# Forward step reordered, and the depthwise convolution done by 64x64 quarter-array matmuls

## The diff under test

1. Convolution: a C unit is now a pair of channel blocks (ci, ci+1). Each tap takes four 64x64 matmuls of 512 columns in place of two of 128x128: rows 0-63 and 64-127 write different banks, and the output halves are exchanged so that both banks are filled by one pair. `diag` shrinks to 64 columns, and its 20 small products per head become two broadcast ones. The biases are permuted to match. A pair waits until both banks are empty.
2. The 16 Q units and 8 C pairs now lie in all 16 steps of pass1 and the even steps of pass2 (one Q or one pair each); odd steps of pass2 carry none. K comes first, in both channel blocks. In pass1 there are 12 Q units (before: 12) and 4 pairs (before: 4 single C units); in pass2 4 Q and 4 pairs (before: 4 Q and 12 single C).
3. In pass2 the order on TensorE is state product, next scores, numerators, gates, unit; on VectorE the state update comes first, the score weighting after the reciprocal, and the gate product of chunk t is formed in step t+1; on ScalarE the scaled numerator comes before the gates' activations.
4. The loads of wqk for head H+2 are issued at other steps, K half earlier.

```diff
-    units = []
-    for kind, ci in (("Q", 2), ("Q", 3), ("C", 2), ("Q", 0), ("C", 3), ("Q", 1), ("C", 0), ("C", 1)):
-        units += [(kind, ci, g) for g in range(NG)]
+    def both(kind, c0, g):
+        return [(kind, c0, g), (kind, c0 + 1, g)]
+
+    units = both("Q", 2, 0)
+    for g in range(1, NG):
+        units += both("Q", 2, g) + both("C", 2, g - 1)
+    units += both("Q", 0, 0) + both("C", 2, NG - 1)
+    for g in range(1, NG):
+        units += both("Q", 0, g)
+    for g in range(NG):
+        units += both("C", 0, g)
...
+    starts = [k for k, u in enumerate(units) if u[0] == "Q" or u[1] % 2 == 0]
+    in_step = {}
+    for i, k in enumerate(starts):
+        in_step[i if i < NT else NT + 2 * (i - NT)] = (k,) if units[k][0] == "Q" else (k, k + 1)
...
-    UNDER = {5: 1, 6: 1, 9: 1, 10: 1, 11: 1, 12: 1, 13: 1, 14: 1, 15: 1}
+    UNDER = {5: 1, 6: 1, 9: 1, 10: 1, 11: 2, 13: 1, 14: 1, 15: 2}
...
-    W_AT = (Q_LAST - NT + 1, Q_LAST - NT + 2)
+    K_LAST = unit_at[("Q", 3, NG - 1)] + 1
+    W_AT = (0, 2 * (starts.index(Q_LAST - 1) - NT) + 1)
...
-            diag = tile(st, "diag", [4, 5, 128], BF16)
+            diag = tile(st, "diag", [4, 5, 64], BF16)
...
-                if n >= 2:
-                    e.wait_ge(a_un, n - 1)
-                out = ps_unit[n % 2]
                 if kind == "Q":
+                    if n >= 2:
+                        e.wait_ge(a_un, n - 1)
+                    out = ps_unit[n % 2]
                     if H == 0:
                         e.wait_ge(a_xt, 2 * (g + 1))
                         e.wait_ge(v_xt, 2 * (g + 1))
                     mm(out, [(wqk[:, c, ci * 128:(ci + 1) * 128], xT[:, c, g * 512:(g + 1) * 512]) for c in range(8)]).then_inc(p_un, 1)
-                else:
+                elif ci % 2 == 0:
                     if k == place(H, ("C", 2, 0)):
                         e.wait_ge(v_dg, H + 1)
                         e.wait_ge(g_zero, H // NH + 1)
-                    e.wait_ge(a_un, H * NU + place(H, ("Q", ci, min(g + 1, NG - 1))) + 1)
-                    mm(out, [(diag[:, ci, j, :], qkpre[:, slot_of[ci], g * 512 + j:g * 512 + j + 512]) for j in range(5)]).then_inc(p_un, 1)
+                    e.wait_ge(a_un, n)
+                    e.wait_ge(a_un, H * NU + place(H, ("Q", ci + 1, min(g + 1, NG - 1))) + 1)
+                    for j in range(5):
+                        col = slice(g * 512 + j, g * 512 + j + 512)
+                        for oh in range(2):
+                            for ih in range(2):
+                                rows, s = slice(ih * 64, ih * 64 + 64), (oh + ih) % 2
+                                ins = e.matmul(ps_unit[ih][oh * 64:oh * 64 + 64, :], diag[rows, ci + s, j, :], qkpre[rows, s, col],
+                                               start=(j == 0), stop=(j == 4))
+                                if j == 4 and oh == 1:
+                                    ins.then_inc(p_un, 1)
...
                 for t in range(NT):
                     n = H * NT + t
                     tc_ = slice(t * 128, (t + 1) * 128)
-                    if t == 0:
-                        e.wait_ge(wog_ld, 32 * (H + 1))
-                        e.wait_ge(a_fo, 16)
-                    e.wait_ge(a_b, n_b(sq, h, True, t))
-                    mm(ps_b, [(xT[:, c, tc_], wog[:, c, :]) for c in range(8)]).then_inc(p_b, 1)
                     if t < NT - 1:
+                        m = n_pp(H, True, t)
+                        if t == 0:
+                            e.wait_ge(a_b, n_b(sq, h, True, 0))
+                        e.wait_ge(v_ks, m + 1)
+                        e.wait_ge(v_pp, m)
+                        for dc in range(2):
+                            ins = mm(ps_p[:, dc * 256:(dc + 1) * 256], [(ksc[:, m % 2, dc * 128:(dc + 1) * 128], vtok[:, t, 0:256])])
+                        ins.then_inc(p_pp, 1)
                         scores(H, t + 1)
                     e.wait_ge(v_sp, 2 * n + 2)
                     if n >= 2:
...
                     if t < NT - 1:
                         pb += [(kt[:, c, tc_], cbb[:, NT - 1 - t, c, :]) for c in range(2)]
                     mm(ps_nb[:, 0:257], pb).then_inc(p_num, 1)
-                    if t < NT - 1:
-                        m = n_pp(H, True, t)
-                        e.wait_ge(v_ks, m + 1)
-                        e.wait_ge(v_pp, m)
-                        for dc in range(2):
-                            ins = mm(ps_p[:, dc * 256:(dc + 1) * 256], [(ksc[:, m % 2, dc * 128:(dc + 1) * 128], vtok[:, t, 0:256])])
-                        ins.then_inc(p_pp, 1)
+                    if t == 0:
+                        e.wait_ge(wog_ld, 32 * (H + 1))
+                        e.wait_ge(a_fo, 16)
+                    e.wait_ge(a_b, n_b(sq, h, True, t))
+                    mm(ps_b, [(xT[:, c, tc_], wog[:, c, :]) for c in range(8)]).then_inc(p_b, 1)
                     if h + 1 < NH:
-                        unit(H + 1, NT + t)
+                        for k in in_step.get(NT + t, ()):
+                            unit(H + 1, k)
                     else:
                         u_unit(sq, NT + t)
...
+                    e.wait_ge(v_rr, n + 1)
+                    if n >= 2:
+                        e.wait_ge(v_h, n - 1)
+                    act(tmp[:, t % 2, :], ps_nb[:, 0:256], AF.Identity, scale=rr[:, t % 2, 1 - t % 2, :]).then_inc(a_tmp, 1)
                     e.wait_ge(p_b, n_b(sq, h, True, t) + 1)
                     e.wait_ge(v_g, n)
                     act(tgs[:, 0, :], ps_b[:, 0:256], AF.Tanh, scale=0.5)
                     act(tgs[:, 1, :], ps_b[:, 256:512], AF.Silu).then_inc(a_b, 1)
-                    e.wait_ge(v_rr, n + 1)
-                    if n >= 2:
-                        e.wait_ge(v_h, n - 1)
-                    act(tmp[:, t % 2, :], ps_nb[:, 0:256], AF.Identity, scale=rr[:, t % 2, 1 - t % 2, :]).then_inc(a_tmp, 1)
                     if h + 1 < NH:
-                        unit(H + 1, NT + t)
+                        for k in in_step.get(NT + t, ()):
+                            unit(H + 1, k)
...
-                for ci in range(4):
-                    cg = (0 if ci < 2 else 8) + (H % NH) * 2 + ci % 2
-                    for j in range(5):
-                        ins = e.tensor_scalar(diag[:, ci, j, :], identb[:, :], par[:, P_CW + cg * 5 + j:P_CW + cg * 5 + j + 1], None, ALU.mult)
+                for c0 in (0, 2):
+                    at = P_CW + (4 * c0 + (H % NH) * 2) * 5
+                    ins = e.tensor_tensor(diag[:, c0:c0 + 2].rearrange("p a b m -> p (a b) m"), idenths[:, :].unsqueeze(1).broadcast_to([128, 10, 64]),
+                                          par[:, at:at + 10].unsqueeze(2).broadcast_to([128, 10, 64]), ALU.mult)
                 ins.then_inc(v_dg, 1)
...
+            def gate(H, t):
+                e.wait_ge(a_b, n_b(H // NH, H % NH, True, t) + 1)
+                e.scalar_tensor_tensor(gst[:, t % 6, :], tgs[:, 0, :], 1.0, tgs[:, 1, :], ALU.add, ALU.mult).then_inc(v_g, 1)
...
                     if t < NT - 1:
-                        weigh(H, t + 1)
+                        state(H, True, t)
                     e.wait_ge(p_num, n + 1)
                     den = ps_n.rearrange("p (a b) -> p a b", a=3)[:, k2:k2 + 2, 256:257]
                     at = [GC * 2 * NH * NT + h * NT + t, (GC * 2 + 1) * NH * NT + h * NT + NT - 1 - t, (GC * 2 + 2) * NH * NT + h * NT + t]
                     a, b = at[k2:k2 + 2]
                     clv = gx.rearrange("p g h t -> p (g h t)")[:, a:b + 1:b - a].unsqueeze(2)
                     e.scalar_tensor_tensor(dd[:, k2], den, -1.0, clv, ALU.mult, ALU.max).then_inc(v_da, 1)
-                    e.wait_ge(a_b, n_b(sq, h, True, t) + 1)
-                    y_tile(H, t)
+                    if t > 0:
+                        gate(H, t - 1)
                     e.wait_ge(v_da, n + 1)
                     e.tensor_tensor(dd[:, k2], dd[:, k2], den, ALU.max).then_inc(v_db, 1)
                     e.wait_ge(v_db, n + 1)
                     e.reciprocal(rr[:, k2], dd[:, k2]).then_inc(v_rr, 1)
                     if t < NT - 1:
-                        state(H, True, t)
-                    e.scalar_tensor_tensor(gst[:, t % 6, :], tgs[:, 0, :], 1.0, tgs[:, 1, :], ALU.add, ALU.mult).then_inc(v_g, 1)
+                        weigh(H, t + 1)
+                    y_tile(H, t)
                     if t + 2 < NT - 1:
                         k_scale(H, True, t + 2)
                     e.wait_ge(a_tmp, n + 1)
```

More of the change, by code:

```diff
@@ L67, in _params @@
     p[:, P_CW:P_CW + 80] = cw.reshape(5, 16, 128).transpose(2, 1, 0).reshape(128, 80)
-    p[:, P_CB:P_CB + 16] = np.asarray(inp["conv_qk_b"][0], np.float32).reshape(16, 128).T
+    cb = np.asarray(inp["conv_qk_b"][0], np.float32).reshape(8, 2, 2, 64)
+    slots = np.stack([cb[:, 0, 0], cb[:, 1, 0], cb[:, 1, 1], cb[:, 0, 1]], 1)
+    p[:, P_CB:P_CB + 16] = slots.reshape(16, 128).T
     bm = np.asarray(inp["b_merge"][0], np.float32)
@@ L102, in build @@
```

(35 more changed lines are left out.)

## What the kernel has to compute

```python
u_a, z_a, q, k, v, o, z_b, gates, g_a, g_b = split(rms_norm(x) @ w_in)
y_a = pool_branch(u_a) * silu(z_a)
qk = silu(centred_depthwise_conv(concat([q, k]), conv_w, conv_b))    # 5 taps, per channel
# 4 heads of 256, both directions, in 16 chunks of 128 tokens:
#   state  C = keep * C + add * (k * w).T @ v         (f32)
#   h = (scores @ v + q @ C_prev) / max(|den|, ...)
h = h_fwd + h_bwd
y_b = rms_norm_per_head(h) * sigmoid(o) * silu(z_b)
out = (sigmoid(g_a) * (y_a @ w_a) + sigmoid(g_b) * (y_b @ w_b)) @ w_out
y = x + rms_norm(out)
```

## Where the time went without the edit

| what | value |
|---|---|
| median (range), 3 runs | 1802.38 us (1801.59 to 1806.03) |
| profiled execution | 1805.37 us |
| its span, slowest core (3) | 1803.5 us |
| spans of the cores | 1792.1 to 1803.5 us |
| busy PE / PEld / DVE / ACT / POOL | 94% / 50% / 48% / 41% / 27% |
| chain that ended last | PE 83%, issue 4%, DMA 4%, DVE 4%, POOL 2%, ACT 2% |
| granted TensorE clock, core 3 | 0.987 |

### Profiler output for the unedited kernel

The page is one execution under the profiler, slowest core; times in us unless marked ns, Lnnn a source line. Parts: engine busy times, 40 slices in busy tenths (PEclk is TensorE's granted clock), DMA queues, the critical chain, the costliest instruction groups (busy, mean ns, idle before and its releaser), DMA issues.

```text
span 1803.5 us, 32926 instructions; the slowest of 8 cores (1792.1 to 1803.5 us)
## 1 busy us (share of the span) xinstructions
PE 1702.0 (94%) x9714; PEld 894.1 (50%) x9714; DVE 859.1 (48%) x2199; ACT 738.7 (41%) x1640; POOL 484.6 (27%) x675
## 2 busy tenths in 40 slices
PE   4899999999999999998878999999999999999986
PEld 3455555655555444443433456555565554444432
DVE  5336758485574211113671486675846641111134
ACT  5565555555443211113444555555554431111122
POOL 4101313022122133333550031130311221343235
PEclk9999999999999999999999999999999999999999
DMA  8941614325023733424772233161230282442246
GB/s 198 174 68 37 80 19 55 37 35 94 13 38 42 87 35 36 47 24 117 246 229 39 36 40 56 27 80 20 54 60 4 41 93 32 45 47 24 24 150 223
DMA packets 215402, 126.56 MB, mean 70 GB/s; under 512 B 141888, under 2 KB 200384, under 8 KB 215232
## 3 DMA queue, kind: packets, MB, share of 16 engines
q0 software_dynamic: 124848, 52.99, 24.8%
q1 hardware_dynamic: 90384, 71.47, 15.3%
HBM read 137.57 MB, written 18.87 MB: 87 GB/s over the span
## 4 chain that ended last, share of the span: by engine, by line
PE 83%; issue 4%; DMA 4%; DVE 4%; POOL 2%; ACT 2%; SPq 0%; POOLq 0%; DVEq 0%; ACTq 0%
PE ps_u L405 34%; PE ps_b L405 22%; PE ps_n L405 14%; PE ps_p L405 6%; PE ps_s L405 5%; DMA xin<-x 3%; DVE yo L1119 1%; DMA wv<-w_in 1%; POOL rso L1279 1%; ACT L698 1%; PE ps_n L630 0%; POOL yo L1284 0%; POOL rto L1278 0%; DVE sp L1024 0%; DVE xn L909 0%
## 5 line engine op out<-in xcount | busy, mean ns | idle before, releaser
L405 PE MATMUL ps_u<-xT,wqk 128*128 128x512 bf16 x1024 | 244.8, 386 | 10.5 <-ACT qkt L698 7.1
L405 PE MATMUL ps_b<-wog,xT 128*128 128x512 bf16 x1024 | 241.9, 379 | 0.0
L1214 POOL TENSOR_SCALAR cbf<-cst,gx 128x512 bf16<-128x512 f32 x120 | 87.1, 726 | 341.1 <-DVE cst L999 313.8
L999 DVE SCALAR_TENSOR_TENSOR cst<-cst,gx,ps_p 128x512 f32<-128x512 f32 x168 | 125.5, 747 | 88.9 <-PE ps_p L405 80.0
L1260 POOL TENSOR_TENSOR mgT<-tA,tB 128x512 bf16<-128x512 f32 x64 | 80.9, 1263 | 306.4 <-DVE tB L1106 306.4
L405 PE MATMUL ps_u<-qkpre,diag 128*128 128x512 bf16 x640 | 158.4, 381 | 1.5 <-ACT qkt L698 0.8
L405 PEld LDWEIGHTS ps_b<-wog,xT 128*128 128x128 bf16 x1024 | 99.8, 98 | 119.0
L405 PEld LDWEIGHTS ps_u<-xT,wqk 128*128 128x128 bf16 x1024 | 101.0, 99 | 114.4 <-issue 19.8
L723 ACT CAST qkpre<-ps_u 128x512 bf16<-128x512 f32 x128 | 75.0, 587 | 129.2 <-PE ps_u L405 129.2
L698 ACT ACTIVATE tmp<-ps_n,rr 128x256 f32<-128x256 f32 x128 | 61.0, 476 | 158.5 <-DVE rr L1074 158.5
L405 PE MATMUL ps_n<-ybT,w 128*128 128x512 bf16 x512 | 121.0, 379 | 0.0
(11 more groups left out here) (222 smaller groups left out, 3095.7 us busy)
## 6 DMA issues: line engine op xcount, KB each, us to landing
xin<-x SPq DMA_DIRECT2D x32, 512.0 KB, 7.6
xre<-x SPq DMA_DIRECT2D x32, 512.0 KB, 4.4
y<-yo SPq DMA_DIRECT2D x32, 512.0 KB, 2.9
wqk<-w_in POOLq DMA_DIRECT2D x16, 512.0 KB, 8.5
wog<-w_in POOLq DMA_DIRECT2D x16, 512.0 KB, 8.2
w<-w_in POOLq DMA_DIRECT2D x32, 256.0 KB, 5.3
wv<-w_in POOLq DMA_DIRECT2D x8, 512.0 KB, 5.6
wza<-w_in POOLq DMA_DIRECT2D x8, 512.0 KB, 6.0
```

What stands on the lines that cost most here:

```text
L405: ins = e.matmul(out, l, r, start=(i == 0), stop=(i == n - 1))
L999: e.scalar_tensor_tensor(cst32[:, n % 2, :, :], cst32[:, (n - 1) % 2, :, :], gxs(GK, 0 if fwd else 1, H % NH, i), src, ALU.mult, ALU.add). ...
L1214: e.tensor_scalar(cbf[:, (t + 1) % 2, :, 0:256], cst32[:, m % 2, :, :], gxs(GS, 0, h, t + 1), 1.0, ALU.mult, ALU.mult).then_inc(g_cf, 1)
```

## Timing with the edit

The edit cost 1.5% of the run time.

The changed kernel took 1828.9 us (1827.02 to 1835.44, 4 runs) beside 1802.38 us for the kernel before: ratio 1.0147, 95% interval 1.0125 to 1.017. It is 26.5 us slower, where 21 us less was forecast. The profiled execution took 1828.67 us; its slowest core spans 1827.0 us.

What follows compares the result with a forecast made beforehand. The prediction took TensorE to bound the kernel where the change acts, with VectorE close behind. From 1802 us it took 30 us gained in pass2 and added 9 us given back, for 1781 us, range 1758 to 1808.

Steps and rivals of the forecast that it cites:

- Four quarter matmuls of a tap run at the same time, a pair costs about one old unit: Convolution on TensorE: a pair costs about 1.08 us, so each head saves eight units, 8.6 us, all in pass2.
- VectorE holds the odd steps at about 3.65 us per step, a gain of 5 us per head, 30 us for six: Pass2: VectorE's 3.55 us holds odd steps, even ones are longer; estimated 3.65 us per step, 58.4 us per head against 63.5.
- The forecast's bound: Pass2: VectorE's work hardly shrinks, so its 3.55 us per step holds the empty odd steps.
- took the new order for a gain: Pass2 steps: state first removes the wait for the gates, so TensorE and VectorE overlap imperfectly, at 3.65 us per step.
- the forecast's 5 us: Pass2: gain per head, from 63.5 us before to an estimated 58.4 us.
- 8.6 us saved by TensorE: Pass2: eight convolution units saved per head; TensorE alone would need 54.9 us, 3.43 us per step.
- Given back: 3 us per sequence ahead of pass1, 3 us in pass1: Before head 0, waits for both banks cost 6 us in all; in pass1, shape switches and weight loads 3 us.
- Quarter matmuls overlap only two at a time, 1837 us: Pair costs 2.16 us; pass1 grows 26 us, pass2 gains nothing, 9 us given back; slower by over 0.3%: chance 0.16.

## Afterwards

### Why the prediction was wrong

The prediction gave 1781 us (1758 to 1808) and the change was slower, 1828.9 against 1802.38 us. The main cause: the new places and order opened waits that more than ate what the quarter arrays saved. In pass2 of the six heads that carry units TensorE was busy for 36.7 us less (398.6 to 361.9 us, medians of the cores) and idle for 32.4 us more. Of that, 17.4 us are waits for GpSimd's cast of the state, 8.4 us for the scaled keys and 5.7 us for the gates to be read from their bank. Three waits were taken away by an edit each, and gave 23.5 us (GpSimd's root issued a step later), 12.8 us (on top of that, the gates' matmuls first in each pass2) and 9.8 us (separate banks for the pairs ahead of pass1). Together that is 46.1 us, if they add, against a net loss of 26.5 us. With the first two the kernel took 1792.55 us, ratio to before 0.9925 (0.9902 to 0.9948), so these two alone turn the result.

- "Four quarter matmuls of a tap run at the same time, a pair costs about one old unit": right in kind. In pass2 with no waits around it 20 quarter matmuls took 1.21 us in the chain, 5 full ones 1.08 us. The Trainium skill (TensorEngine Tiling (Array Packing), Tiling Modes) has four independent tiles at 64x64, and a drain when the mode changes. The trace agrees with both so far as 20 matmuls of a quarter take little over the time of 5, and two matmuls of 256 columns take 0.33 us in the chain behind a pair and 0.22 us behind full-array matmuls. With full arrays in the same places the kernel took 1844.5 us, ratio to before 1.0219 (1.0191 to 1.0246), so the quarter arrays are worth 15.6 us here (13 by the ratios), net of their bank waits.
- "VectorE holds the odd steps at about 3.65 us per step, a gain of 5 us per head, 30 us for six": this is the step that failed. Pass2 of the six heads gained 4.3 us in all (404.1 to 399.8 us). VectorE was not what held it. With the root moved, pass2's chain was TensorE alone, at 3.48 us per step, and VectorE was busy for 3.02 us per step, not for the 3.55 us it took in the kernel before. What held the changed kernel was GpSimd, through its order of issue: once in four steps it waits for ScalarE's square and then computes the root for 1.4 us, and the next state's cast stands behind. Moving the root one step later brought pass2 to 378.7 us. The same list was harmless as long as every step had a unit. With the new order alone TensorE had no such waits, while with full arrays in the new places it had 17 of them, 13.9 us. So the empty odd steps exposed them. The forecast's bound was a real one for the old order only: with that order and the new units VectorE was busy for 7.10 of 7.91 us in two steps, 3.95 us per step, and the chain ran through it.
- The prediction took the new order for a gain and priced it only in steady steps. At the start of a pass2 it puts the gates, whose 1.73 us covered VectorE's hand-over from the backward pass, behind the operations that need that hand-over. The order alone, in the kernel before, took 1817.25 us, ratio 1.0083 (1.0054 to 1.0112), with 11.4 us of waits for the scaled keys at the 8 starts. With the two repairs pass2 of the six heads took 368.3 us, 6.0 us per head below before. That the forecast's 5 us is near it is luck: it came from 8.6 us saved by TensorE and a bound by VectorE, and with the repairs VectorE was not the bound. The pairs cost 0.24 us more each than was put in, about 1 us per head, and a further 1 us per head is the wait for the gates' bank.
- "Given back: 3 us per sequence ahead of pass1, 3 us in pass1", 9 us in all: this term failed too, by 21 us. The price was set from one emptying of a bank. Up to the first pass1 the loss was 4.3 us, in pass1 4.7 and 8.5 us, from the last pass2 of the first sequence to the first pass1 of the second 11.7 us (of which one start of pass2 is a little over 1), and 1.0 us at the end. Ahead of pass1 a pair fills both banks, so TensorE idles for both emptyings, and it pays twice: behind such gaps the same pair took 2.40 us instead of 1.32 us, and the granted clock of the stage fell from 0.93 to 0.81 of 2.4 GHz, that is, more of it ran at 1.2 GHz. With banks of its own for the pair the clock there was 0.94 and the second sequence gained 13.7 us. The first sequence gained nothing, and what would repair it was not tried. In pass1 TensorE was busy for 7.8 us more, and idle for 5.4 us more, waiting for ScalarE to deliver the projection that a pair reads or to empty banks. This was not tried by itself.
- "Quarter matmuls overlap only two at a time, 1837 us", the rival for the slow side, lies near the measured time, but by a mechanism that did not occur. Its sum also left out that at 2.16 us a pair pass2 still drops 4 x 1.08 us per head, 26 us in six: by its own terms it gives 1811 us.
- Left open: six waits, 5.7 us in all, where pass1's first product waits for the last gates to be read from their bank. No experiment took them away. Nor were the loads of weights, which are issued at other steps, tried by themselves; TensorE's waits for a DMA were 2.7 us before and 3.4 us after.

### What to carry to other kernels

Before thinning a step by speeding up its longest engine, list for every other engine, in its own order of issue, what stands ahead of the operation that this step waits for, and what that in turn waits for: a rare side task (here once in four steps) in another engine's list cost nothing until the slack went, and then 23.5 us. Price a new order at the first and last step of a loop too, where long independent work covers the hand-over. A unit that fills all buffers of its kind has no overlap left with their emptying, and here this weighed most where units run back to back.

### What the runs showed that was not expected

VectorE became lighter by the order alone. The scaling of keys (128x256, bf16) took 0.28 us in pass1 of the kernel before. In pass2 it took 0.72 us where it began while GpSimd's cast of the state ran, 103 times of 240, as these lines of a step show (start us, duration us):

```profile
305.39 0.73 POOL L1214 TENSOR_SCALAR cbf<-cst,gx 128x512 bf16<-128x512 f32 x1 [3.00 <-DVE cst L999]
305.48 0.72 DVE L981 TENSOR_SCALAR ksc<-ktok,gx 128x256 bf16<-128x256 bf16 x1
```

In the changed kernel the score weighting and y lie between, and the scaling never began beside a cast. Over the execution:

```profile
L1015 DVE TENSOR_SCALAR ksc<-ktok,gx 128x256 bf16<-128x256 bf16 x240 | 67.1, 283 | 5.3 <-DMA ktok<-qkt 5.2 <-DVE gpost L1190 0.2
```

The same line of the kernel before is 112.4 us, 472 ns each. The Trainium skill (SBUF — State Buffer, SBUF: two separate sides) has a port pair that a GpSimd instruction and a VectorE instruction, if that has two inputs in SBUF or runs in a 2-port mode, take in turn, each for the whole instruction. The trace agrees for the cast: the scaling ends 0.08 us behind the cast that ran when it began. Beside GpSimd's root (128x4) it took 0.28 us, 18 times in the changed kernel, so that much smaller instruction did not hold it. VectorE has 45 us less to do. Whether this saved time, no run separates. With the root moved a step takes 3.48 us, of which VectorE is busy for 3.02. An estimate from these figures: with the 0.44 us of each scaling back, VectorE would be at 3.46 us, hardly below what TensorE needs.
